# Shift rows on a semaphore of their own, modulation one batch behind the norm, second pair's queries a batch later

### Which function is being tuned?

```python
x = _post_norm(x, g1 * y_lat, ln_g[i, 0], ln_b[i, 0])                 # LN(alpha*x + g1*y)
f_lat = _peer((x * (1.0 + sc2) + sh2).reshape(-1, d), peer_w_q[i], peer_sub_keys[i], peer_u[i], peer_v[i])
x = _post_norm(x, g2 * f_lat.reshape(x.shape), ln_g[i, 1], ln_b[i, 1])

# _peer, for each chunk hc of 128 tokens and each of 8 heads:
q = (hc @ w_q)                                   # queries, two halves of 128
s = einsum(q, sub_keys)                          # scores of 2 x 128 keys
top 16 of each half, then top 16 of the 16x16 sums -> 16 expert indices, softmax g
u = take(u_tab, idx); act = gelu(dot(u, hc))
out += (g * act) * take(v_tab, idx)
```

### Which lines change?

The load of the shift rows counts on a semaphore of its own, `sh2_in`, and only the modulation waits for it; the norm waits for the three other loads. A step is put between norm and modulation of each of the two tiles. The steps of ScalarE and TensorE (square roots, transposes and their copies) are moved to fit, and SECOND, the slot from which the second pair's queries run, grows by one.

```diff
--- before.py
+++ after.py
@@ -2054,7 +2054,7 @@
     EARLY, LAG = 3, 2
     FIRST = 2 * (PH - EARLY) + 2 * LAG + 1
     POST = FIRST + 8 * HEADS + 4
-    SECOND = POST + 2 * 2 * PAIR + 3 + 6
+    SECOND = POST + 2 * 2 * PAIR + 3 + 7
     with Stage(nc, "late") as s:
         acc = s.ps("acc", [P, 2, 2, HALF])
         side = s.ps("side", [P, 4, HALF])
@@ -2090,8 +2090,8 @@
         wq_in = [s.sem(f"wq_in{u}") for u in range(2)]
         q_ps, qT_copied, s_ps, sc_ready, row_used, dot_done, x_done = (
             s.sem(n) for n in ("q_ps", "qT_copied", "s_ps", "sc_ready", "row_used", "dot_done", "x_done"))
-        wo_in, g1_in, ln1_in, o_ps, r_done, p_step, p_var, p_root, h2_ready, turn_ps, turn_done = (
-            s.sem(n) for n in ("wo_in", "g1_in", "ln1_in", "o_ps", "r_done", "p_step", "p_var", "p_root", "h2_ready", "turn_ps", "turn_done"))
+        wo_in, g1_in, ln1_in, sh2_in, o_ps, r_done, p_step, p_var, p_root, h2_ready, turn_ps, turn_done = (
+            s.sem(n) for n in ("wo_in", "g1_in", "ln1_in", "sh2_in", "o_ps", "r_done", "p_step", "p_var", "p_root", "h2_ready", "turn_ps", "turn_done"))
 
         def q_bank(h):
             return side[:, 2 * (h % 2), :]
@@ -2125,7 +2125,7 @@
                 load_wq(PH)
                 load_wq(PH + 1)
                 sp.wait_ge(o_ps, 2 * PAIR)
-                sp.dma_start(late.sh2, mod_row(mod, 1, LAT, SH2)).then_inc(ln1_in, 16)
+                sp.dma_start(late.sh2, mod_row(mod, 1, LAT, SH2)).then_inc(sh2_in, 16)
                 for n in range(PH + 2, 2 * PH):
                     load_wq(n)
                 for t in range(T):
@@ -2234,7 +2234,7 @@
                     def normal(t):
                         xt = x[:, CTX_TILES + PAIR + t, :]
                         if t == 0:
-                            dve.wait_ge(ln1_in, 64)
+                            dve.wait_ge(ln1_in, 48)
                         p_steps.link(dve, norm_scale(nc, dve, p_steps, xt, p_mv, late.ln1, (p_root, t + 1)))
                         p_steps.link(dve, norm_shift(nc, xt, xt, p_mv, late.ln1))
 
@@ -2242,6 +2242,7 @@
                         to = late.h2[:, h2_of[PAIR + t], :]
                         if t == 0:
                             dve.wait_ge(dot_done, PH * TOPK)
+                            dve.wait_ge(sh2_in, 16)
                         p_steps.link(dve, nc.vector.tensor_tensor(to, x[:, CTX_TILES + PAIR + t, :], late.sc2, ALU.mult))
                         nc.vector.tensor_tensor(to, to, late.sh2, ALU.add).then_inc(h2_ready, 1)
 
@@ -2256,6 +2257,7 @@
                         statistics(t)
                         yield
                         normal(t)
+                        yield
                         modulate(t)
                         yield
 
@@ -2381,13 +2383,15 @@
                     root(0)
                     yield
                     yield
+                    yield
                     root(1)
                     yield
                     turned(0)
                     yield
                     yield
+                    yield
                     turned(1)
-                    slot += 5
+                    slot += 7
                     while slot < SECOND:
                         slot += 1
                         yield
@@ -2497,11 +2501,13 @@
                             for _ in range(3):
                                 yield
                     slot += 2 * 2 * PAIR + 3
+                    yield
                     turn(0)
                     yield
                     yield
+                    yield
                     turn(1)
-                    slot += 2
+                    slot += 4
                     while slot < SECOND:
                         slot += 1
                         yield
```

### What did one profiled run look like?

The page is one execution under the profiler, slowest core; times in us unless marked ns, Lnnn a source line. Parts: engine busy times, 40 slices in busy tenths (PEclk is TensorE's granted clock), DMA queues, the critical chain, the costliest instruction groups (busy, mean ns, idle before and its releaser), DMA issues. The chain is left out here.

```text
span 4283.8 us, 35060 instructions
## 1 busy us (share of the span) xinstructions
PE 3556.6 (83%) x10096; PEld 1746.4 (41%) x10096; DVE 2874.4 (67%) x7009; ACT 1291.8 (30%) x2982; POOL 1448.5 (34%) x1304
## 2 busy tenths in 40 slices
PE   6878999999878888888887778879987798777777
PEld 4644344443354343433433325545443364233232
DVE  2554677787657777677777754556888566777775
ACT  2612245553222222222222221313444122222222
POOL 0012333333224444444444430013443233444443
PEclk8989999999989999999999999989999899999998
DMA  7559999999879999999999982249999799999998
GB/s 302 231 198 396 383 366 340 372 352 373 305 295 407 413 414 403 400 407 401 410 410 405 416 371 77 95 172 389 416 405 409 310 359 381 408 420 415 412 415 345
DMA packets 232288, 1520.68 MB, mean 355 GB/s; under 512 B 25024, under 2 KB 25664, under 8 KB 62368
## 3 DMA queue, kind: packets, MB, share of 16 engines
q0 software_dynamic: 184704, 1342.31, 77.6%
q1 hardware_dynamic: 47328, 176.05, 10.6%
q10 hardware_dynamic: 64, 0.10, 0.0%
HBM read 1511.97 MB, written 6.39 MB: 354 GB/s over the span
## 5 line engine op out<-in xcount | busy, mean ns | idle before, releaser
L1491 PE MATMUL peer_acc<-peer_ring,peer_diag 128*128 128x512 f32 x2048 | 982.2, 628 | 251.8 <-ACT peer_diag L1386 251.6
L2528 PE MATMUL late_acc<-late_ring,late_diag 128*128 128x512 f32 x2048 | 985.7, 630 | 225.8 <-ACT late_diag L2326 225.4
L2147 POOL DMA_INDIRECT late_ring<-in_uv,late_idx x512 | 569.4, 1112 | 967.6 <-PE late_acc L2528 637.4
L1255 POOL DMA_INDIRECT peer_ring<-in_uv,peer_idx x512 | 596.5, 1165 | 784.1 <-PE peer_acc L1491 579.4
L2196 DVE SCALAR_TENSOR_TENSOR late_ring<-late_ring,late_h 128x1024 f32<-128x1024 f32 x512 | 616.9, 1223 | 221.8 <-DMA late_ring<-in_uv,late_idx 217.4
L1305 DVE SCALAR_TENSOR_TENSOR peer_ring<-peer_ring,peer_h2b 128x1024 f32<-128x1024 f32 x512 | 618.4, 1223 | 215.9 <-DMA peer_ring<-in_uv,peer_idx 210.2
L1491 PEld LDWEIGHTS peer_acc<-peer_ring,peer_diag 128*128 128x128 f32 x2048 | 390.3, 199 | 791.6 <-issue 427.9
L2528 PEld LDWEIGHTS late_acc<-late_ring,late_diag 128*128 128x128 f32 x2048 | 395.1, 200 | 771.7 <-issue 426.9
L1642 POOL DMA_INDIRECT both_ring<-in_uv,both_idx x256 | 272.9, 1066 | 774.5 <-PE both_acc L2031 504.7
L2031 PE MATMUL both_acc<-both_ring,both_diag 128*128 128x512 f32 x1024 | 479.1, 613 | 42.9 <-ACT both_diag L1833 42.8
L1691 DVE SCALAR_TENSOR_TENSOR both_ring<-both_ring,carry_h 128x1024 f32<-128x1024 f32 x256 | 305.8, 1223 | 82.8 <-DMA both_ring<-in_uv,both_idx 80.4
(11 more groups left out here) (344 smaller groups left out, 3800.9 us busy)
## 6 DMA issues: line engine op xcount, KB each, us to landing
front_work<-in_mod_w SPq DMA_DIRECT2D x12, 2048.0 KB, 14.6
carry_region<-in_mod_w SPq DMA_DIRECT2D x24, 1024.0 KB, 12.2
carry_region<-in_w_in SPq DMA_DIRECT2D x40, 512.0 KB, 6.8
late_region<-in_peer_wq SPq DMA_DIRECT2D x16, 1024.0 KB, 9.5
carry_region<-in_gate_w SPq DMA_DIRECT2D x12, 768.0 KB, 6.0
carry_region<-in_peer_wq SPq DMA_DIRECT2D x8, 1024.0 KB, 10.3
peer_wq<-in_peer_wq SPq DMA_DIRECT2D x8, 1024.0 KB, 13.9
peer_ring<-in_uv,peer_idx POOLq DMA_INDIRECT x512, 10.7
```

The source lines that it names most:

```text
L1255: pool.indirect_dma_start(out=ring[:, k % RING, :], out_offset=None, in_=a["uv"], in_offset=bass.IndirectOffsetOnAxis(ap=idx[u][:, k:k + 1 ...
L1491: last = nc.tensor.matmul(acc[:, t % 2, h, :], diag[:, k % RING, :], ring[:, k % RING, D + h * HALF:D + (h + 1) * HALF], start=g % PH == 0 ...
L2147: pool.indirect_dma_start(out=ring[:, k % RING, :], out_offset=None, in_=a["uv"], in_offset=bass.IndirectOffsetOnAxis(ap=idx[u][:, k:k + 1 ...
L2528: last = nc.tensor.matmul(acc[:, t % 2, h, :], diag[:, k % RING, :], ring[:, k % RING, D + h * HALF:D + (h + 1) * HALF], start=g % PH == 0 ...
```

### How long did it take before?

| | |
|---|---|
| Time, median of 3 runs | 4289.44 us (4281.27 to 4298.15) |
| Profiled execution, its own time | 4285.61 us |
| Its span | 4283.8 us |
| PE / DVE / ACT / POOL busy | 83% / 67% / 30% / 34% |
| Mean granted TensorE clock | 0.948 |
| HBM traffic over the span | 354 GB/s |

### What did the forecast say?

It took a chain of batches to bound the kernel at the change, then TensorE for 140 us, then full DMA engines at 415 GB/s. 9 us saved, about 1 given back, makes 8 us: 4281 us, range 4268 to 4293.

### Faster or slower?

New time over old: 0.9968, so close to no change.

| | before | after |
|---|---|---|
| Time, median of 20 runs each, taken together | 4296.11 us (4281.27 to 4307.83) | 4282.78 us (4265.86 to 4289.90) |
| Ratio to before | 1 | 0.9968, 95% interval 0.9960 to 0.9977 |
| Span of the profiled execution | 4283.8 us | 4288.1 us |
| Mean granted TensorE clock in it | 0.948 | 0.946 |

The change makes the kernel 13.3 us (0.3%) faster; the interval is 9.9 to 17.2 us of 4296. The profiled execution of the kernel after is nevertheless the longer one by 4.3 us: at 4289.90 us it is the slowest of its twenty, and that of the kernel before, at 4285.61 us, is 10.5 us faster than its median. Single executions scatter by more than the change brings, so the two traces can't be compared span against span. They can be compared stretch by stretch, and the gathers of the last stage (512 of them, in the same order in both) are good marks for that.

A forecast was written before the change was run, and what follows sets the result against it.

The forecast's parts named there:

- The remaining wait: VectorE's wait for the load of the shift rows, estimated to fall from 14.2 to about 5 us.
- TensorE has work during the wait: TensorE gets one more batch's diagonals at about 3402 and goes on to it, instead of standing until 3415.
- The queries a batch later cost nothing: Queries start a batch later, but their first scores are needed several batches after they are made: no cost.
- The forecast's way to a slower kernel: Wait stays near 8 us, turns only move waits, 140 us of queries at clock 0.9: about 4298 us; slower 0.06.
- The 9 us saved: On VectorE, from norm, one more batch and its routing fitting ahead of the wait for the shift rows.
- about 1 given back: 8 us: Turns spread over two more batches and small waits for diagonals cost about 1 of the 9 us saved.
- Within half a per cent: The whole kernel's time stays within 0.5% of before: chance 0.84.
- The forecast's bound on the gain: Over 0.5% faster (below 4268) needs more than all lost DMA time, some 17 us around the wait: chance 0.10.

### Why was the prediction nearly right, and where it missed?

The main cause of the outcome: VectorE stood 14.2 us in front of the first late norm, waiting for the load of the shift rows, and held up the batches behind it. The change lets the norm, the dots of one more batch and one search for experts go ahead of that wait, which is 4.5 us long then. The kernel became 13.3 us faster, 4296.11 to 4282.78 us, ratio 0.9968 (0.9960 to 0.9977).

- **The two halves of the change.** The forecast took the semaphore and the moved steps as one thing: the norm and a batch get ahead of the load. Runs of the halves bear that out. With the semaphore alone the wait is 10.3 us and the time that of before (ratio 0.9998, 0.9985 to 1.0011); with the moved steps alone the wait is 15.0 us and the time again that of before (1.0006, 0.9992 to 1.0021). With the load issued 490 us earlier instead, and no step moved, the wait is gone and the kernel gains as much as by the change, within the noise (0.9974, 0.9959 to 0.9988).
- **The remaining wait.** Estimated as 14.2 less the norm's 2.6, a batch's 3 and the search's 3.5, about 5 us; measured 4.54 us. The load still starts when the last projection ends, as said.
- **TensorE has work during the wait.** It was to go on to the next batch at once instead of standing; the trace shows the two batches joined in one run of 16 matmuls, and its wait at the transposes of the late tiles fell from 10.9 to 3.9 us.
- **The queries a batch later cost nothing.** From 3440 us to the end VectorE has no wait for scores in either trace. The forecast's way to a slower kernel was a wait left near 8 us and a granted clock of 0.9 in the query stretch; the wait is 4.5 us, and the clock is 0.99 before and after.
- **The 9 us saved, which held.** VectorE's wait became 9.6 us shorter, and once both late tiles were modulated VectorE was 9.3 us ahead (66.3 us after the 187th gather of the stage instead of 75.6). The other kernels say the same: with the semaphore alone 3.9 us less wait and 3.9 us of lead, with the load issued early and no step moved 14.2 us and 13.6 us.
- **The size of the gain, which was off.** The step that missed was the end of the sum, "about 1 given back: 8 us". The measured gain is 13.3 us, and 8 lies below its interval (9.9 to 17.2). The traces show nothing given back: the lead is 9.3 us once both late tiles are modulated and 9.7 us at the last gather. Where the 3.6 us between 9.7 and 13.3 come from stays open; that is one trace of each kernel, and single traces differ by 3 to 4 us in work that is the same. A larger number seen at the wait itself is no explanation: from the 197th to the 199th gather it took 15.0 us less than before, but that is the one batch that was put ahead of the wait, and the lead afterwards is smaller. The lower clock after a stall explains little either: batches that take 3.60 us took 5.29 and 5.40 us before, and the kernel after has two such as well, of 5.55 and 5.40 us.
- **The time, which was hit by luck.** The forecast of 4281 us started from 4289.4, the median of three runs; over 20 runs the kernel before takes 4296.1. A start 6.7 us too low and a gain 5.3 us too small offset each other.
- **Within half a per cent.** The forecast's bound on the gain was the DMA time lost in the 40 us around the wait, some 17 us. Nothing measured goes beyond it by more than the noise: in 80 us from the same point of the work the DMA engines were busy for 0.73 before and 0.92 after, 15.2 us more, and no kernel with this wait shortened or removed gained more than 15.1 us by the medians (the widest interval ends at 17.6 us, ratio 0.9959).

### What carries over to other kernels?

A consumer that waits for the full count of a shared semaphore waits for the latest load on it, also for data that only a later instruction reads. But splitting the count brings little more than the work that stands between the two waits (here the norm's 2.6 us, and 3.9 us less wait): look at what the engine can run there, and put a batch of the main loop between them, or load the data earlier into a tile that is free. When executions scatter by more than the change brings, compare the traces between marks that both have, such as the n-th gather, and not by their spans. Take the mark behind the place where work was reordered: at the reordered batch itself the lead reads 15.0 us here, behind it 9.3 us.

### What did the runs show of the hardware?

- A short stall is paid twice by TensorE. In the kernel before it had no work from 3405.4 to 3415.0 us, and from 3415 to 3422 the granted clock was 0.52, that is the lower level, 1.2 GHz, for most of that time. 8 matmuls that take 3.60 us before the stall took 5.29 us then, and 5.40 us after a further wait of 4.4 us:

```profile
3412.00:3422.00 10.00, 5.51 (x13) 3.21 (x14) 9.32 (x20) 2.18 (x4) 0.00 (x0) 0.52 0.19 78
3415.00:3422.00 7.00, 5.51 (x13) 3.21 (x14) 6.39 (x17) 2.18 (x4) 0.00 (x0) 0.52 0.00 1
...
3401.77 3.60 PE L2528 MATMUL late_acc<-late_ring,late_diag 128*128 128x512 f32 x8
...
3418.46 5.29 PE L2528 MATMUL late_acc<-late_ring,late_diag 128*128 128x512 f32 x8 [1.48 <-ACT late_diag L2326]
...
3428.19 5.40 PE L2528 MATMUL late_acc<-late_ring,late_diag 128*128 128x512 f32 x8 [4.44 <-ACT late_diag L2326]
```

- The change does not end that. In the kernel after TensorE waits 3.9 and 2.7 us, and the next batch takes 5.55 us:

```profile
3429.81 5.55 PE L2534 MATMUL late_acc<-late_ring,late_diag 128*128 128x512 f32 x8 [2.72 <-ACT late_diag L2328]
```

- The DMA engines of the kernel before fall to 0.19 in the 10 us from 3412, and from 3415 to 3422 they move nothing (0.00), though VectorE had been waiting since 3395: the ring of eight slots had work in hand, gathers were still issued until 3407.4, and the gap in the transfers came some 17 us after its cause. The wait that explains such a gap stands to the left of it.
